# Half of the u slabs moved beside the v slabs, v products with tokens as rows, selection on 88 of 256 sums, gate matrix from slab 32

## The chip, the cores and the metric

The kernel runs on one core of a Trainium2 chip. The metric is the device time of one execution in microseconds; the profile of one execution gives the span from the first to the last instruction, which is a little shorter. PE is TensorE (PEld its weight load), DVE VectorE, ACT ScalarE, POOL GpSimd, SP SyncE.

## What is computed

A block for 512 tokens of width 1024. A convolution branch and an attention branch are gated, merged and added to x; then comes a mixture of 16384 small experts (the "PEER" layer). Only this second part is touched. Cut to it:

```python
q = (ht @ peer_wq).reshape(T, 8, 2, 128)
s = einsum('thpd,hpkd->thpk', q, peer_keys)            # two scores per head over 128 keys
sv, si = top_k(s, 16)
cand = (sv[..., 0, :, None] + sv[..., 1, None, :])     # 16 x 16 sums per token and head
cidx = si[..., 0, :, None] * 128 + si[..., 1, None, :]
top, pos = top_k(cand.reshape(T, 8, 256), 16)
eidx = take_along_axis(cidx, pos)                      # 128 experts per token
g = softmax(top)
a = gelu(einsum('td,thkd->thk', h, peer_u[eidx]))
out = einsum('thk,thkd->td', g * a, peer_v[eidx])
```

All in fp32, x and the outputs included.

## The kernel before

**Tokens in two groups.** For 384 tokens (three tiles of 128, ND) the experts are computed densely: every expert for every token, times a gate matrix that is zero where an expert isn't picked. For the last 128 tokens (tile 3, GT) the 128 picked rows of u and of v per token are gathered from memory: 256 gathers of one row per token, 512 KB each.

**A weight unit** is 128 x 1024 fp32 (512 KB). SP loads it into one of four slots of `stage`; ACT rounds it to fp32r (`round_unit`, L497, `w_hi`); POOL or DVE subtracts to get the low part (`split_unit`, L440 on POOL, L815 on DVE, `w_lo`); PE uses it and frees the slot. Each product is three matmuls, high x high, low x high and high x low. Four semaphores order this: a load waits for the split of the unit four before (`w_split`), a rounding for PE's use of the unit four before (`w_used`).

**u slabs** (`slab`, L1278 to L1280): 128 units of 128 experts. PE makes 24 matmuls (8 chunks of D x 3) of 384 columns, ACT applies gelu (L709) and writes 192 KB to the scratch `a_scratch` (the A spill).

**Beside them**: DVE selects (`topk`, L1069 to L1086): per token tile and head two lists of 16 by five scans over 128 columns each, then the 256 sums (L1081) and five scans over 256 columns. 32 such units run in the order of the heads. ACT takes the exponentials at slab 27, DVE turns positions into expert indices (`indices`, L1103 to L1140) for tile 3 first, PE transposes the lists behind slabs 32, 35 and 38. POOL splits up to slab 41.

**The gate matrix** is built from slab 40 on in six turns of 12 slabs, 64 tokens each: DVE makes one-hot rows for 8 tokens (`hot_batch`, L1180 to L1184, five operations), PE multiplies them (24 small matmuls, L1501), ACT copies the sums out (L741) and writes 2 MB of 16 KB pieces to `g_scratch` twice a turn. In the same turns, DVE makes 20 row dots (`dot`, L1145) from gathered u rows (POOL, L460, four row slots, an index copy L456 before each).

**v slabs** (`v_slab`, L1526 to L1528): 128 units. SP reads gate and A tiles for four slabs at a time (768 KB each, the gate tile in pieces of 512 bytes). DVE multiplies (`multiply`, L1213), ACT rounds (L761), DVE takes the low part (`coef_lo`, L1219). PE sums over all slabs in eight banks, one per chunk of D: 24 matmuls of 384 columns with v as weights. Beside them, one gathered v row per slab is added on DVE (L1245). At the end, tile 3's sum is transposed into the banks (L1541), scaled and added to x (L1257).

Every engine works off its own queue in order. Units are issued by loops whose bodies are written out by hand, so an engine that waits holds all that stands behind it.

## Time and profile before

| | us |
|---|---|
| median of 3 runs | 1783.68 (1782.01 to 1784.19) |
| the profiled execution | 1786.27 |
| its span | 1784.5 |
| PE busy | 1660.3 (93%) |
| DVE busy | 1420.8 (80%) |
| ACT, POOL busy | 695.1 (39%), 607.4 (34%) |
| moved by DMA | 443.82 MB, 249 GB/s on average |

Matmuls overlap, so a matmul's length is not its cost: the distance from start to start is. The same holds for short DVE operations that follow one another. In a list of starts, the difference of two starts is therefore used for the pace.

### The profile page before, as it was taken

The page shows a single profiled execution, that of the slowest core. Times are in us where ns is not written, and L with a number is a line of the kernel's source. Part 1 is how long each engine was busy: PE and PEld are TensorE (multiplying, and loading weights), DVE is VectorE, ACT ScalarE, POOL GpSimd, SP SyncE. Part 2 cuts the span into 40 slices and gives each one's busy share as a digit, 9 for nine tenths or more (in the row PEclk, how much of TensorE's full clock was granted, in tenths as well). Part 3 has the DMA queues.
Part 4 walks back from the last instruction along what each step waited for, and adds up shares of the span by engine and source line. Part 5 has one row for each costly group of instructions (what it writes and reads, how often), then busy time and mean ns, then how long its engine had stood idle before and what let it go on. Part 6 is the DMA issues. An engine that isn't in the chain of part 4 may idle for free.

```text
span 1784.5 us, 29098 instructions
## 1 busy us (share of the span) xinstructions
PE 1660.3 (93%) x9345; PEld 1510.1 (85%) x9345; DVE 1420.8 (80%) x2563; ACT 695.1 (39%) x987; POOL 607.4 (34%) x633
## 2 busy tenths in 40 slices
PE   2899889999899996899898899899999999999998
PEld 1675447887688996798898898899999999999998
DVE  7795646657599999988898898865888888888886
ACT  4331655233434333254454454443333333333331
POOL 2100000101234554555555555541333333333331
PEclk8999789999999998899999999999999999999999
DMA  7521114655322554488898998988999999999996
GB/s 248 175 95 36 60 41 152 222 187 189 118 83 96 178 170 131 153 290 329 320 338 335 336 335 322 357 300 318 341 343 352 349 338 350 354 336 349 354 339 227
DMA packets 182381, 443.82 MB, mean 249 GB/s; under 512 B 13728, under 2 KB 95776, under 8 KB 180656
## 3 DMA queue, kind: packets, MB, share of 16 engines
q1 hardware_dynamic: 118768, 234.91, 38.4%
q0 software_dynamic: 42784, 156.26, 23.6%
q10 hardware_dynamic: 20768, 51.89, 7.8%
q8 instruction: 33, 0.54, 0.1%
q14 instruction: 28, 0.23, 0.0%
HBM read 388.47 MB, written 54.53 MB: 248 GB/s over the span
## 4 chain that ended last, share of the span: by engine, by line
PE 61%; DVE 24%; DMA 7%; issue 4%; ACT 3%; DVEq 0%; POOL 0%; ACTq 0%; POOLq 0%; SPq 0%
PE bank L1528 10%; PE bank L1527 10%; PE bank L1526 10%; PE bank L1278 8%; PE bank L1279 7%; PE bank L1280 7%; DMA sb_x<-u_rows_dram,sb_scr 4%; DVE sb_scr L1081 2%; DVE sb_wide L1184 2%; DVE sb_x L1145 2%; DMA a_scratch<-sb_scr 2%; PE bank L1501 2%; PE bank L1389 1%; DVE sb_scr L829 1%; DVE sb_w_lo L815 1%
## 5 line engine op out<-in xcount | busy, mean ns | idle before, releaser
L1278 PE MATMUL bank<-sb_act_hi,sb_w_hi 128*128 128x384 f32 (+1 forms) x1424 | 511.8, 359 | 14.4 <-POOL sb_w_lo L440 13.6
L1279 PE MATMUL bank<-sb_act_lo,sb_w_hi 128*128 128x384 f32 (+1 forms) x1424 | 503.1, 353 | 0.0
L1280 PE MATMUL bank<-sb_act_hi,sb_w_lo 128*128 128x384 f32 (+1 forms) x1424 | 503.0, 353 | 0.0
L497 ACT ACTIVATE sb_w_hi<-sb_stage 128x1024 fp32r<-128x1024 f32 x324 | 342.3, 1057 | 377.0 <-PE bank L1528 329.4
L815 DVE TENSOR_TENSOR sb_w_lo<-sb_stage,sb_w_hi 128x1024 fp32r<-128x1024 f32 x266 | 324.4, 1220 | 98.8 <-ACT sb_w_hi L497 92.2
L1528 PE MATMUL bank<-sb_mix_hi,sb_w_lo 128*128 128x384 f32 x1024 | 342.0, 334 | 0.0
L1527 PE MATMUL bank<-sb_mix_lo,sb_w_hi 128*128 128x384 f32 x1024 | 342.0, 334 | 0.0
L1526 PE MATMUL bank<-sb_mix_hi,sb_w_hi 128*128 128x384 f32 x1024 | 342.0, 334 | 0.0
L1278 PEld LDWEIGHTS bank<-sb_act_hi,sb_w_hi 128*128 128x128 f32 x1424 | 271.9, 191 | 36.6 <-POOL sb_w_lo L440 15.0
L1279 PEld LDWEIGHTS bank<-sb_act_lo,sb_w_hi 128*128 128x128 f32 x1424 | 271.9, 191 | 15.2 <-issue 0.5
L1280 PEld LDWEIGHTS bank<-sb_act_hi,sb_w_lo 128*128 128x128 f32 x1424 | 270.8, 190 | 15.9
L456 POOL COPY sb_scr<-sb_scr 128x1 uint32 (+1 forms) x256 | 121.6, 475 | 384.0 <-DVE sb_scr L1245 252.2
L460 POOL DMA_INDIRECT sb_x<-u_rows_dram,sb_scr x128 | 161.8, 1264 | 103.4 <-POOL sb_scr L456 97.3
L440 POOL TENSOR_TENSOR sb_w_lo<-sb_stage,sb_w_hi 128x1024 fp32r<-128x1024 f32 x56 | 137.6, 2459 | 171.7 <-ACT sb_w_hi L497 148.3
L1528 PEld LDWEIGHTS bank<-sb_mix_hi,sb_w_lo 128*128 128x128 f32 x1024 | 192.2, 188 | 0.0
L1527 PEld LDWEIGHTS bank<-sb_mix_lo,sb_w_hi 128*128 128x128 f32 x1024 | 192.2, 188 | 0.0
L1526 PEld LDWEIGHTS bank<-sb_mix_hi,sb_w_hi 128*128 128x128 f32 x1024 | 192.2, 188 | 0.0
L460 POOL DMA_INDIRECT sb_x<-v_dram,sb_scr x128 | 146.5, 1145 | 101.7 <-POOL sb_scr L456 98.2
L1145 DVE CUSTOM_DVE_ANT_0 sb_x<-sb_x,sb_htok 128x1024 f32<-128x1024 f32 x128 | 153.3, 1218 | 23.4 <-DMA sb_x<-u_rows_dram,sb_scr 23.0
L1245 DVE SCALAR_TENSOR_TENSOR sb_scr<-sb_x,sb_scr 128x1024 f32<-128x1024 f32 x128 | 163.5, 1277 | 0.2
L1219 DVE TENSOR_TENSOR sb_mix_lo<-sb_scr,sb_mix_hi 128x384 fp32r<-128x384 f32 x128 | 71.5, 558 | 107.1 <-ACT sb_mix_hi L761 107.1
L741 ACT ACTIVATE sb_scr<-bank 128x512 f32<-128x512 f32 x96 | 101.0, 1150 | 142.5 <-PE bank L1501 142.5
(192 smaller groups left out, 1767.2 us busy)
## 6 DMA issues: line engine op xcount, KB each, us to landing
sb_stage<-u_dram SPq DMA_DIRECT2D x128, 512.0 KB, 3.9
sb_stage<-v_dram SPq DMA_DIRECT2D x128, 512.0 KB, 6.5
sb_stage<-w_front_dram SPq DMA_DIRECT2D x68, 512.0 KB, 3.3
a_scratch<-sb_scr ACTq DMA_DIRECT2D x128, 192.0 KB, 4.1
g_scratch<-sb_scr ACTq DMA_DIRECT2D x12, 2048.0 KB, 9.6
sb_scr<-g_scratch SPq DMA_DIRECT2D x32, 768.0 KB, 7.9
sb_scr<-a_scratch SPq DMA_DIRECT2D x32, 768.0 KB, 10.6
sb_scr<-w_ada_dram POOLq DMA_DIRECT2D x32, 512.0 KB, 4.4
```

Source lines behind the costliest of these rows:

```text
L440: nc.gpsimd.tensor_tensor(w_lo[:, slot, :], stage[:, slot, :], w_hi[:, slot, :].bitcast(F32), ALU.subtract).then_inc(w_split, 1)
L460: pool.indirect_dma_start(rows[:, b, :], None, table, bass.IndirectOffsetOnAxis(ap=idxc[:, b:b + 1], axis=0)).then_inc(row_in[b], 16)
L497: nc.scalar.activation(w_hi[:, slot, :], stage[:, slot, :], ACT.Copy).then_inc(w_round, 1)
L815: nc.vector.tensor_tensor(w_lo[:, slot, :], stage[:, slot, :], w_hi[:, slot, :].bitcast(F32), ALU.subtract).then_inc(w_split, 1)
L1145: nc.vector.tensor_tensor_reduce(rows[:, b, :], rows[:, b, :], htok[:, :], 1.0, 0.0, ALU.mult, ALU.add, dot4[:, b:b + 1]).then_inc(dot_ok, 1)
L1245: nc.vector.scalar_tensor_tensor(out=acc, in0=rows[:, b % 4, :], scalar=w3[:, bass.ds(r, 1)], in1=acc, op0=ALU.mult, op1=ALU.add).then_inc ...
L1278: nc.tensor.matmul(out, w_hi[:, slot, w], rhs_hi[:, dc, :], start=(i == 0), stop=False)
L1279: nc.tensor.matmul(out, w_hi[:, slot, w], rhs_lo[:, dc, :], start=False, stop=False)
L1280: last = nc.tensor.matmul(out, w_lo[:, slot, w], rhs_hi[:, dc, :], start=False, stop=(i == len(dcs) - 1))
L1526: nc.tensor.matmul(bank[m][:, 0:ND], w_hi[:, slot, w], mix_hi[:, c, 0:ND], start=first, stop=False)
L1527: nc.tensor.matmul(bank[m][:, 0:ND], w_hi[:, slot, w], mix_lo[:, c, 0:ND], start=False, stop=False)
L1528: last = nc.tensor.matmul(bank[m][:, 0:ND], w_lo[:, slot, w], mix_hi[:, c, 0:ND], start=False, stop=final)
```

## The change

- **Mixed steps.** Only 64 u slabs (EARLY) are computed ahead and spilled, and one more (FUSED). Then come 16 laps of 4 steps. A step has the v slab of an old u slab (its A read back), the next new u slab, and the v slab of the new one before (its gelu still on chip). SP's, ACT's, DVE's and PE's loops are rewritten for it (`lap_loads`, `lap_ops`).
- **v products** have the tokens as rows of the result: 128 tokens x 512 columns of D, the coefficients as weights, v as the moving side; 18 matmuls of 512 columns. Six banks hold the sums, two are for new u slabs. At the end the sums are copied to SBUF and transposed.
- **Gathers and dots** leave the gate stage. Eight row slots (the buffers of x and `wide`), the index column used in place, four gathers a step (two u rows, two v rows), eight dots ahead beside slabs 56 to 63; the gelu of the dots once a lap, eight at a time.
- **Selection** keeps 88 of the 256 sums (those whose ranks can be among the best 16), in three small adds; two units' second levels are interleaved. Tiles 0 and 1 first, with their lists; then 2 and 3. More small operations turn a position into two ranks.
- **Order.** Exponentials at slabs 6 and 27, lists behind slabs 12 and 14 and one behind the first gate turn; gate matrix from slab 32, in six turns of 4 slabs. POOL splits up to slab 33.
- **Gate scratch** is laid out by four experts: written in pieces of 512 bytes, read back as 6 KB per partition; the product reads it with a step of four words.

```diff
-EXP_SLAB = 27
-LIST_SLABS = (32, 35, 38)
-G_FIRST = 40
-G_UNITS = 12
+EARLY = 64
+STEPS = SLABS - EARLY
+CAND = ((0, 1, 16, 0), (1, 3, 8, 16), (4, 12, 4, 40))
+CANDS = 88
+EXP_SLABS = {6: (0, 1), 27: (2, 3)}
+LIST_SLABS = (12, 14)
+G_FIRST = 32
+G_UNITS = 4
 G_TURNS = ND // (2 * TB)
 G_LAST = G_FIRST + G_TURNS * G_UNITS
 POOL_FIRST, POOL_LAST = WQ0 + 2, FRONT + G_FIRST + 2
...
+LATE_LIST = DT - 1
...
+FUSED = FRONT + EARLY
+STEP0 = FUSED + 1
+LAP = 4
+LAPS = STEPS // LAP
+PICKS_LAP = PICKS // LAPS
+ROWS = 8
+EARLY_DOTS = PICKS_LAP
 C_RING = 8
-C_LEAD = 3
...
+            load(FUSED, FUSED % RING, u_d[EARLY:EARLY + 1]).then_inc(w_in[FUSED % RING], 16)
...
+                for k in range(LAP):
+                    unit_load(3 * k, v_d[bass.ds(lap * LAP + k, 1)])
+                    if k == 1 and not last:
+                        old_g(lap + 1, 1 - s, first)
+                        old_a(lap + 1, 1 - s, first)
+                    if not (last and k == LAP - 1):
+                        unit_load(3 * k + 1, u_d[bass.ds(lap * LAP + (EARLY + 1 + k), 1)])
+                    if first and k == 0:
+                        for i in range(2):
+                            sp.wait_ge(gw_out[i], 16 * G_TURNS)
+                        old_g(0, 0, True)
+                        old_a(0, 0, True)
+                        new_g(0, 0, True)
...
-            with pool.Fori(WQ0 // RING + 1, (FRONT + EARLY_SLAB) // RING) as turn:
+            with pool.Fori(WQ0 // RING + 1, (FRONT + G_FIRST) // RING) as turn:
                 for slot in range(RING):
                     split_unit(turn * RING + slot, slot)
+            for n in range(FRONT + G_FIRST, POOL_LAST):
+                split_unit(n, n % RING)
...
-                nc.gpsimd.tensor_copy(idxc[:, b:b + 1], idx3[:, which, bass.ds(k, 1)]).then_inc(col_ok, 1)
-                pool.wait_ge(col_ok, k + (which * PICKS + 1))
-
-                pool.nop(nofuse=True)
-                pool.indirect_dma_start(rows[:, b, :], None, table,
-                                        bass.IndirectOffsetOnAxis(ap=idxc[:, b:b + 1], axis=0)
-                                        ).then_inc(row_in[b], 16)
...
+                pool.indirect_dma_start(row(g), None, v_rows_d if which else u_rows_d,
+                                        bass.IndirectOffsetOnAxis(ap=idx3[:, which, k:k + 1], axis=0)
+                                        ).then_inc(row_in[g % ROWS], 16)
+
+            for g in range(EARLY_DOTS):
+                if g == 4:
+                    pool.wait_ge(g_ok, ND // 4)
+                gather(g, 0, g)
+            g = EARLY_DOTS
+            for step_ in range(STEPS):
+                for which in range(2):
+                    for k in range(2):
+                        pick = 2 * step_ + k + (0 if which else EARLY_DOTS)
+                        if pick < PICKS:
+                            gather(g, which, pick)
+                            g += 1
...
+                for tt in EXP_SLABS.get(q, ()):
+                    act.wait_ge(tk_ok, tt + 1)
+                    v = top[:, tt, :, :].rearrange("p h k -> p (h k)")
+                    nc.scalar.activation(v, v, ACT.Exp).then_inc(te_ok, 1)
...
-                        nc.scalar.activation(gb[:, s, :, o:o + 4].rearrange("p j t -> p t j"),
-                                             bank[j % 4][:, :].rearrange("p (t j) -> p t j", t=4),
+                        nc.scalar.activation(gb[:, s, :, o:o + 4, :].rearrange("p a t b -> p t a b"),
+                                             bank[j % 4][:, :].rearrange("p (t a b) -> p t a b", t=4, b=4),
                                              ACT.Copy).then_inc(g_cp, 1)
...
-                            act.dma_start(g_d[bass.ds(it * 2 + s, 1)].rearrange("a p n -> p (a n)"),
-                                          gb[:, s, :, :].rearrange("p j t -> p (j t)")).then_inc(gw_out[s], 16)
+                            act.dma_start(g_d[:, :, bass.ds(it * (8 * TB) + 4 * TB * s, 4 * TB)].rearrange("a p n -> p a n"),
+                                          gb[:, s, :, :, :].rearrange("p a t b -> p a (t b)")).then_inc(gw_out[s], 16)
...
+            for q in range(G_LAST, EARLY + 1):
+                slab(0, 4, q)
...
+            def c_high(idx, pos, unit):
+
+                act.wait_ge(c_mul, idx + 1)
+                act.wait_ge(w_used, unit - 3 * LAP + 1)
+                nc.scalar.activation(mix_hi[:, pos % C_RING, 0:ND], cf[:, pos % 2, :], ACT.Copy).then_inc(c_hi, 1)
...
+            def gelu_dots(lap, par):
+                act.wait_ge(row_used, lap * (2 * PICKS_LAP) + (EARLY_DOTS if isinstance(lap, int) and lap == 0 else EARLY_DOTS - 2))
+                nc.scalar.activation(g8, dot8[:, par, :], ACT.Gelu).then_inc(g8_ok, 1)
...
-            for h in range(PH):
-                for tt in range(TT):
-                    topk(tt, h)
...
+                    for a0, na, nb, off in CAND:
+                        a = sv[:, tt, 2 * h, a0:a0 + na].rearrange("p (k o) -> p k o", o=1).to_broadcast([P, na, nb])
+                        b = sv[:, tt, 2 * h + 1, 0:nb].rearrange("p (o k) -> p o k", o=1).to_broadcast([P, na, nb])
...
+                for part in range(5):
+                    for u_, (tt, h) in enumerate(units):
+                        v, ix = top[:, tt, h, :], pos[:, tt, h, :]
+                        dve.wait_ge(step, last[u_])
...
+                    link(nc.vector.tensor_copy(ranks[:, 0:2, :], ranku))
+                    r8, r4, rp = ranks[:, 0, :], ranks[:, 1, :], ranks[:, 2, :]
+                    link(nc.vector.tensor_scalar(r8, r8, -1.0, 0.0, ALU.add, ALU.max))
+                    link(nc.vector.scalar_tensor_tensor(out=r8, in0=r4, scalar=-6.0, in1=r8, op0=ALU.add, op1=ALU.max))
+                    mark(nc.vector.tensor_scalar(rstart, r8, 8.0, 8.0, ALU.mult, ALU.add))
+                    mark(nc.vector.tensor_scalar(rstart2, r8, 4.0, 24.0, ALU.mult, ALU.add))
...
+                                                 rstart.rearrange("p (h k) -> p h k", h=PH), ALU.subtract))
...
             dve.wait_ge(ro_ok, 1)
-            for at_ in range(TT):
+            for h in range(PH):
+                topk_pair([(0, h), (1, h)])
+            for tt in range(2):
+                below_top(tt)
+            for tt in range(2):
                 for part in range(3):
...
+                    indices(tt, part)
+            for tt in range(2, TT):
+                for h in range(0, PH, 2):
+                    topk_pair([(tt, h), (tt, h + 1)])
+                below_top(tt)
+            for tt in range(2, TT):
+                for part in range(3):
+                    indices(tt, part)
...
+            def old_product(idx, pos, turns, s, k):
+                dve.wait_ge(old_in[s], turns * 16)
+                dve.wait_ge(at_in[s], turns * 16)
+                c_product(idx, pos, a_old[s][:, k, :], g_old[s][:, :, k])
+
+            def new_product(idx, pos, turns, s, k, gelus):
+                dve.wait_ge(new_in[s], turns * 16)
+                dve.wait_ge(ge_ok, gelus)
+                c_product(idx, pos, ga[:, k % 2, :], g_new[s][:, :, k])
+
...
+                for k in range(LAP):
+                    idx = lap * (2 * LAP) + 2 * k
+                    split_at(3 * k + 2)
+                    new_product(idx + 1, 2 * k + 1, turns, s, k, lap * LAP + (EARLY + k + 1))
+                    take(2 * k)
+                    split_at(3 * k + 3)
+                    c_low(idx + 1, 2 * k + 1)
+                    if not (last and k == LAP - 1):
+                        if k < LAP - 1:
+                            old_product(idx + 2, 2 * k + 2, turns, s, k + 1)
+                        else:
+                            old_product(idx + 2, 2 * k + 2, turns1, 1 - s, 0)
+                    take(2 * k + 1)
+                    split_at(3 * k + 4)
+                    if not (last and k == LAP - 1):
+                        c_low(idx + 2, 2 * k + 2)
+                    if k == 0:
+                        dve.wait_ge(g8_ok, lap + 1)
+                        nc.vector.tensor_tensor(w8, w3[:, bass.ds(lap * PICKS_LAP, PICKS_LAP)], g8, ALU.mult
+                                                ).then_inc(w8_ok, 1)
+                        dve.wait_ge(w8_ok, lap + 1)
+                    add(2 * k)
+                    add(2 * k + 1)
...
+            def lists(tt):
+                pe.wait_ge(ijw_ok, tt + 1)
+                if tt == LATE_LIST:
+                    pe.wait_ge(g_cp, 2 * TB // 4)
...
+                    lists(LIST_SLABS.index(q))
...
+            pe.wait_ge(ijt_cp, 3 * LATE_LIST)
...
             g_turn(0, True)
+            lists(LATE_LIST)
...
+            for q in range(G_LAST, EARLY):
+                slab(0, 4, q)
...
+            def v_slab(n, slot, idx, c, first=False, final=False):
...
+                for half in range(2):
+                    w = slice(half * 512, half * 512 + 512)
+                    for tt in range(DT):
+                        out, t = bank[half * DT + tt][:, :], slice(tt * P, (tt + 1) * P)
+                        nc.tensor.matmul(out, mix_hi[:, c, t], w_hi[:, slot, w], start=first, stop=False)
+                        nc.tensor.matmul(out, mix_hi[:, c, t], w_lo[:, slot, w], start=False, stop=False)
+                        last = nc.tensor.matmul(out, mix_lo[:, c, t], w_hi[:, slot, w], start=False, stop=final)
...
-                    nc.tensor.matmul(bank[m][:, 0:ND], w_hi[:, slot, w], mix_hi[:, c, 0:ND], start=first, stop=False)
-                    nc.tensor.matmul(bank[m][:, 0:ND], w_hi[:, slot, w], mix_lo[:, c, 0:ND], start=False, stop=False)
-                    last = nc.tensor.matmul(bank[m][:, 0:ND], w_lo[:, slot, w], mix_hi[:, c, 0:ND], start=False, stop=final)
...
+                for k in range(LAP):
+                    idx, n = lap * (2 * LAP) + 2 * k, lap * (3 * LAP) + (STEP0 + 3 * k)
+                    slot = (STEP0 + 3 * k) % RING
+                    v_slab(n, slot, idx, 2 * k, first=(first and k == 0))
+                    end = last and k == LAP - 1
+                    if not end:
+                        new_slab(n + 1, (slot + 1) % RING, (k + 1) % 2, lap * LAP + (EARLY + k))
+                    v_slab(n + (1 if end else 2), (slot + (1 if end else 2)) % RING, idx + 1, 2 * k + 1, final=end)
...
+                out = bank[(m + 6) % 8]
+                for tt in range(DT):
+                    nc.tensor.transpose(out[:, tt * P:(tt + 1) * P], oend[:, tt, m * P:(m + 1) * P], ident)
+                nc.tensor.transpose(out[:, ND:T], acc[:, m * P:(m + 1) * P], ident).then_inc(t3_ok, 1)
...
-    g_d = nc.dram_tensor("g_scratch", (ND // TB, P, NKEY * TB), F32, kind="Internal").ap()
-    a_d = nc.dram_tensor("a_scratch", (SLABS, P, ND), F32, kind="Internal").ap()
+    g_d = nc.dram_tensor("g_scratch", (NKEY // 4, P, 4 * ND), F32, kind="Internal").ap()
+    a_d = nc.dram_tensor("a_scratch", (EARLY, P, ND), F32, kind="Internal").ap()
```

## Rows read from the trace of the kernel before

**Rows 1.** stretches: us; busy (instructions) of PE, PEld, DVE, ACT, POOL; clock, DMA share, GB/s
```profile
562.50:758.40 195.90, 173.32 (x970) 171.28 (x971) 187.90 (x553) 65.52 (x96) 104.99 (x47) 0.94 0.50 155
758.40:1243.70 485.30, 452.82 (x3266) 442.30 (x3265) 406.06 (x625) 224.16 (x276) 235.92 (x256) 0.97 0.89 328
1243.70:1776.00 532.30, 532.30 (x3072) 532.29 (x3072) 424.29 (x504) 184.65 (x251) 185.79 (x248) 1.00 0.93 335
```

**Rows 2.** waits of PE, 562.5 to 1243 us: total, times, longest
```profile
PE bank L1501 <- DVE sb_wide L1184: 32.5, 17, 3.9
...
PE bank L1486 <- DVE sb_wide L1130: 8.8, 1, 8.8
```

**Rows 3.** waits of ACT, 758.4 to 1181 us: total, times, longest
```profile
ACT sb_scr L709 <- DMA a_scratch<-sb_scr: 37.2, 13, 6.5
```

**Rows 4.** chain that ended last, one gate batch: start, us, what
```profile
818.54 1.38 PE bank L1501 x24
```

**Rows 5.** timeline of DVE at the end: start, us, engine, line, operation [idle before]
```profile
1776.40 5.36 DVE L1257 SCALAR_TENSOR_TENSOR sb_wide<-bank,sb_mod,sb_wide 128x512 f32<-128x512 f32 x8 [8.40 <-PE bank L1541]
```

**Rows 6.** timeline of PE, matmuls of 512 columns, six starts apart
```profile
352.05 0.39 PE L1278 MATMUL bank<-sb_act_hi,sb_w_hi 128*128 128x512 f32 x1
...
353.41 0.39 PE L1278 MATMUL bank<-sb_act_hi,sb_w_hi 128*128 128x512 f32 x1
```

**Rows 7.** chain that ended last, the adds of two selection units
```profile
597.93 2.48 DVE sb_scr L1081
...
610.42 2.46 DVE sb_scr L1081
```

**Rows 8.** timeline of DVE, one selection unit
```profile
490.41 0.49 DVE L1069 MAX8 sb_wide<-sb_scr 128x8 f32<-128x128 f32 x2
...
492.76 1.60 DVE L1081 TENSOR_TENSOR sb_scr<-sb_wide 128x256 f32<-128x256 f32 x1
...
496.77 0.29 DVE L1069 MAX8 sb_wide<-sb_scr 128x8 f32<-128x128 f32 x1
```

**Rows 9.** POOL's splits, 562 to 668 us: ns min/median/max, first and last start
```profile
L440 POOL TENSOR_TENSOR sb_w_lo<-sb_stage,sb_w_hi x25: 2389/2391/2407, 565.4 to 664.3; 128x1024 fp32r<-128x1024 f32 x25
```

**Rows 10.** copies of the key scores: ns min/median/max, first and last start
```profile
L685 ACT ACTIVATE sb_scr<-bank x16: 589/590/597, 472.8 to 561.9; 128x512 f32<-128x512 f32 x16
```

**Rows 11.** timeline of DVE, index lists of two tiles, first and next ones' starts
```profile
676.58 0.22 DVE L1103 TENSOR_SCALAR sb_wide<-sb_wide 128x128 uint32<-128x128 uint32 x1
...
677.64 0.75 DVE L1107 CAST sb_wide<-sb_wide 128x256 bf16<-128x256 uint32 x1
...
688.86 0.22 DVE L1103 TENSOR_SCALAR sb_wide<-sb_wide 128x128 uint32<-128x128 uint32 x1
...
712.63 2.44 DVE L1103 TENSOR_SCALAR sb_wide<-sb_wide 128x128 uint32<-128x128 uint32 x1
```

**Rows 12.** timeline of DVE, gate stage: split, one-hot batch, dots
```profile
760.53 1.22 DVE L815 TENSOR_TENSOR sb_w_lo<-sb_stage,sb_w_hi 128x1024 fp32r<-128x1024 f32 x1
761.67 0.69 DVE L1180 TENSOR_TENSOR sb_wide<-sb_scr 128x1024 bf16<-128x1024 bf16 x1
...
764.68 1.22 DVE L1145 CUSTOM_DVE_ANT_0 sb_x<-sb_x,sb_htok 128x1024 f32<-128x1024 f32 x1
...
765.82 1.22 DVE L1145 CUSTOM_DVE_ANT_0 sb_x<-sb_x,sb_htok 128x1024 f32<-128x1024 f32 x1
```

**Rows 13.** timeline of DVE, v stage: low part, row sum, product, split
```profile
1299.32 0.56 DVE L1219 TENSOR_TENSOR sb_mix_lo<-sb_scr,sb_mix_hi 128x384 fp32r<-128x384 f32 x1 [0.80 <-ACT sb_mix_hi L761]
1299.80 1.28 DVE L1245 SCALAR_TENSOR_TENSOR sb_scr<-sb_x,sb_scr 128x1024 f32<-128x1024 f32 x1
1300.99 0.55 DVE L1213 TENSOR_TENSOR sb_scr<-sb_scr 128x384 f32<-128x384 f32 x1
1301.46 1.22 DVE L815 TENSOR_TENSOR sb_w_lo<-sb_stage,sb_w_hi 128x1024 fp32r<-128x1024 f32 x1
```

**Rows 14.** DMA, 1250 to 1770 us
```profile
DMA packets 98727, 177.84 MB, mean 342 GB/s; under 512 B 4896, under 2 KB 66336, under 8 KB 98720
```

More of the change, by code:

```diff
@@ L366, in slab_load, with tile_free @@
+            def tile_free(lap, first):
                 if not first:
[L367 to L374 removed]
@@ L376, in _ @@
-            for s in range(2):
-                sp.wait_ge(gw_out[s], 16 * G_TURNS)
-            slab_load(0, 0, True)
-            def v_loads(half, s):
-                for slot in range(RING):
-                    load(half * RING + (VBASE + slot), slot, v_d[bass.ds(half * RING + slot, 1)]).then_inc(w_in[slot], 16)
-                if s is not None:
-                    slab_load(half + 1, s)
-            v_loads(0, None)
-            slab_load(1, 1, True)
-            with sp.Fori(0, SLABS // RING // 2 - 1) as tt2:
-                v_loads(tt2 * 2 + 1, 0)
-                v_loads(tt2 * 2 + 2, 1)
@@ new lines, in _ @@
+            lap_ops(0, 0)
+            with act.Fori(0, LAPS // 2 - 1) as j:
+                lap_ops(j, 1)
+                lap_ops(j, 2)
+            lap_ops(LAPS // 2 - 1, 1, last=True)
+            for half in range(2):
+                for tt in (0, 2):
+                    act.wait_ge(o_sum, half * DT + tt + 1)
+                    nc.scalar.activation(oend[:, tt, half * 512:half * 512 + 512], bank[half * DT + tt][:, :],
+                                         ACT.Copy).then_inc(o_cp[half], 1)
@@ L1084, in topk @@
-                link(nc.vector.match_replace(cand2, top[:, tt, h, 0:8], cand, LOWEST))
-                link(nc.vector.max(top[:, tt, h, 8:16], cand2))
-                link(nc.vector.max_index(pos[:, tt, h, 8:16], top[:, tt, h, 8:16], cand2))
-            for h in range(PH):
-                for tt in range(TT):
-                    topk(tt, h)
-            link(nc.vector.tensor_copy(small[:, 80:112].rearrange("p (t h) -> p t h", t=TT), top[:, :, :, 0]))
-            for tt in range(TT):
+                return last
@@ new lines, in accumulate, with c_product @@
+            def accumulate(slot, turns, seen, k):
+                dve.wait_ge(row_in[slot % ROWS], turns * 16)
+                if seen is None:
+                    dve.wait_ge(acc_zero, 1)
+                else:
+                    dve.wait_ge(row_used, seen)
+                nc.vector.scalar_tensor_tensor(out=acc, in0=row(slot), scalar=w8[:, k:k + 1], in1=acc,
+                                               op0=ALU.mult, op1=ALU.add).then_inc(row_used, 1)
+            def c_product(idx, pos, a, g):
+                if not isinstance(idx, int) or idx >= 2:
+                    dve.wait_ge(c_lo, idx - 1)
+                nc.vector.tensor_tensor(cf[:, pos % 2, :], a, g, ALU.mult).then_inc(c_mul, 1)
@@ L1254, in _ @@
+            lap_ops(0, 0)
+            with dve.Fori(0, LAPS // 2 - 1) as j:
+                lap_ops(j, 1)
+                lap_ops(j, 2)
+            lap_ops(LAPS // 2 - 1, 1, last=True)
+            for half in range(2):
+                dve.wait_ge(o_sum, half * DT + 2)
+                nc.vector.tensor_copy(oend[:, 1, half * 512:half * 512 + 512], bank[half * DT + 1][:, :]).then_inc(o_cp[half], 1)
             dve.wait_ge(x2_in, 16)
@@ L1492, in g_turn @@
                     slab(it, G_UNITS, G_FIRST + b)
+                    if b == 0 and not first:
+                        pe.wait_ge(ijt_cp, 3 * DT)
                     for t in [n * HB + k for n in share(TURN_BATCHES, b) for k in range(HB)]:
@@ new lines, in new_slab @@
+            def new_slab(n, slot, par, gelus):
+                pe.wait_ge(w_split, n + 1)
+                pe.wait_ge(ge_ok, gelus)
+                product(bank[6 + par][:, 0:ND], slot, range(DC), act_hi[:, :, 0:ND], act_lo[:, :, 0:ND]).then_inc(w_used, 1)
+            def v_slab(n, slot, idx, c, first=False, final=False):
+                pe.wait_ge(w_split, n + 1)
+                pe.wait_ge(c_lo, idx + 1)
+                for half in range(2):
+                    w = slice(half * 512, half * 512 + 512)
[4 more added lines that the diff above has]
+                        last = nc.tensor.matmul(out, mix_lo[:, c, t], w_hi[:, slot, w], start=False, stop=final)
+                        if final:
+                            last.then_inc(o_sum, 1)
+                if not final:
+                    last.then_inc(w_used, 1)
@@ new lines, in _, with lap_ops @@
+            new_slab(FUSED, FUSED % RING, 0, EARLY - 1)
+            pe.wait_ge(g_cp, ND // 4)
+            def lap_ops(j, off, first=False, last=False):
+                lap = j * 2 + off
+                for k in range(LAP):
+                    idx, n = lap * (2 * LAP) + 2 * k, lap * (3 * LAP) + (STEP0 + 3 * k)
[5 more added lines that the diff above has]
+                    v_slab(n + (1 if end else 2), (slot + (1 if end else 2)) % RING, idx + 1, 2 * k + 1, final=end)
```

431 lines of the change are left out of this document (212 added, 219 removed).

## The prediction

> **What bounds the kernel now.** I read the page first (PE is busy 93% of the span, so the question is where it is not at its own pace), then the stretches [rows 1], then what PE waits for [rows 2], then single instructions for the pace. From the first expert slab (562.5 us) three stages follow. In the last one PE does 128 v slabs of 24 matmuls in 532.3 us with no idle time: 4.159 us a slab, 0.1733 us for a matmul of 384 columns. That stage is PE's. Its DMA engines are 93% busy, and DVE 80%. At the same pace the u slabs would take 128 x 4.159 = 532.4 us, and the 48 batches of gate matmuls 48 x 1.38 = 66.2 [rows 4]. They take 195.9 + 485.3 = 681.2 us, so 82.6 us are lost there: 40 slabs are 166.4, so 29.5 in the first stretch; the other 53.1 in the second. In both DVE ends the waits: the selection with its index lists, then one-hots and row dots in one queue, with gathers at 328 GB/s beside them, and ACT waiting up to 6.5 us for its own spill [rows 3]. So the time is 562.5 + PE's work (532.4 + 66.2 + 532.3) + 82.6 lost + 8.5 from the last v matmul to the end [rows 5].
>
> **The change, part by part.**
>
> *V products the other way round.* 24 matmuls of 384 columns become 18 of 512. Six of those start 1.36 us apart [rows 6], 0.2267 each, whatever their operand, so a v slab costs 4.081 instead of 4.159 us: 128 x 0.078 = 10.0 us gained. The u slabs keep their form.
>
> *Selection.* Now two units take 12.48 us while POOL splits [rows 7] (597.93 to 610.42). The ten first-level scans take 2.35 us a unit, the add and five second-level scans 4.01, of which the add is 1.60 [rows 8]. After: 2 x 2.35 stays; ten scans of 88 columns at about 0.2 us (the pace of those over 128 columns; an estimate) 2.0 and 0.2 to drain; six small adds at about 0.15 (an estimate) 0.9; sum 7.8. The adds still meet POOL's splits (2.39 us each, every 4.16) [rows 9], so I take two POOL periods, 8.3. Bounds: 7.0, and 12.48 if the small adds wait as the large one does. The first eight pairs wait for their scores, the last of which are there at 562.5 [rows 10], so they end near 572 with the subtractions behind them.
>
> *Index lists.* One tile takes 12.3 us while POOL rests (676.58 to 688.86), 23.8 with five splits in it (688.86 to 712.63) [rows 11]: a POOL split adds its 2.4 us to DVE. Nine more small operations are added: 0.22 us (a shift) to 0.75 (a cast) each, so 2.0 to 6.8; I take 2.2, since most are of the shift's size, and leave out 0.6 that only one tile does: 13.9 us. Under steady splits DVE gets 1.77 of 4.16 us: 32.7 us a tile.
>
> *The first 33 slabs.* Tile 0 is listed at 572 + 33 = 605, before PE wants it behind slab 12 (616.6). Tile 1 would be ready at 637; PE waits for it from 625.3, POOL runs dry at 629, and DVE ends at 632.5: 7 us lost, 2 more by the lower clock that follows a stand (the first stretch was granted 0.94 [rows 1]). Tiles 2 and 3 are then selected, 8 x 8.3 = 66.6, to 700. ACT's exponentials sit at slab 27 and wait for that; queued behind them are the roundings from slab 31 on. PE gets there at 702 and goes on at 705.7: 3.8 lost and 1.7 by the clock. Two more index tiles (27.8 us, plus POOL's last three splits, 7.2) and the weight parts (2.2) keep DVE until 737.3; its first split and one-hot batch (1.14 + 3.01 [rows 12]) until 741.6. PE has stood since 715.8: 25.8 lost. That is more than now, since 32 slabs cover the selection and 40 did.
>
> *Gate matrix.* In the 24 slabs now with two batches each, DVE does 1.14 + 2 x 3.01 = 7.16 us, PE 4.16 + 2.76 = 6.92. DVE binds: 24 x 7.17 = 172, and 7 for the late list, its weight parts and PE's return from the lower clock. The last batch ends near 917.8. The dots and gathers, which now cost most of the 53.1, are gone from here. The gate write now goes in pieces of 512 bytes, with the A spill queued behind it on ACT's queue. I price that at nothing because the loads beside it fall (one 512 KB slab per 7.2 us, no gathers); if that cover fails, it is the 37.2 us of [rows 3].
>
> *Mixed steps.* Nine slabs more, 37.4 us, to 955.2; then 128 v slabs and 63 u slabs: 522.4 + 262.0 = 784.4. A step (one u, two v) is 12.32 us of PE. DVE per step, by starts of neighbours [rows 12, 13]: 3 splits x 1.14, 2 products x 0.47, 2 low parts x 0.48, 2 dots x 1.14, 2 row sums x 1.19: 9.98 us. Laid out in order, each split waits for ACT's rounding, and that for PE's slab four before; on that chain DVE stays 5 us ahead of PE, so I charge nothing. POOL has 4 gathers a step and eight row slots; a row is wanted two steps after its slot is free. SP's order changes: three tile loads stand between slab loads, and the wait for the gate writes stands ahead of the third v load, but those writes end some 15 us before. DMA: a lap of four steps moves 12 x 512 KB of slabs, 16 x 512 KB of rows, 3 x 768 KB of tiles, 17.04 MB in 49.3 us: 346 GB/s. The v stage before asks 1408 KB per 4.159 us, 347 GB/s, and gets it without a gap (342 measured inside it [rows 14]), two thirds of its packets below 2 KB; now all but the spill tile's are 4 KB or more. Half of the A spill, 25 MB both ways, is gone.
>
> One load I can't price from a like row: the product now reads the gate tile at every fourth word. It is between 0.47 us (as now; a read that costs less is excluded, since the operation is the same) and 1.1 us, by the cast that scatters 256 elements in 0.75 [rows 11] (384/256 x 0.75). I take 0.47, the nearest in shape; the upper end makes DVE 11.2 of 12.32, still covered. The Trainium skill (Advanced Engine Details and Errata, Memory Cachelines) says that SBUF is served in 16-byte lines and an access stream with a new line each time pays a penalty; that is this stride, and no row here has a DVE read like it. By that rule the price is nearer the upper end; by the row for a plain product it is nothing; the sum is the same.
>
> *End.* Three sums of tokens must be copied and transposed first: I add 0.4 to the 8.5 us.
>
> **Sum.** 955.2 + 784.4 + 8.9 = 1748.5 us span, against 1784.5: 36.0 less. Of these 10.0 are the v products; the losses fall from 82.6 to about 56. The profiled execution took 1786.3 us with 1.8 outside its span; the median of the runs, 1783.68, is 2.6 below it. I take the difference from the median: 1747.7.
>
> **Rivals.**
> *DVE's queue sets the mixed step (slower).* For: DVE waits in order, and in the v stage it stands 0.80 us a slab for ACT although it has time [rows 13]. If the strided product costs 1.1 (DVE 11.2) and two or three such waits per step can't be overlapped, a step is 12.8 to 13.6 us. It beats my gain from 12.32 + 36/64 = 12.88 on; at 13.6 it costs 64 x 1.28 = 82 against the forecast: 1830. Against: those waits exist because DVE is ahead of PE, and they shrink when it isn't. The rule on lines above speaks for this one.
> *DMA holds the mixed steps.* If the stage moves no more than the 335 GB/s of the whole v stage [rows 1], a lap takes 50.9 us, 16 x 1.6 = 25 more: 1773. For: rows are half of the bytes now, all from one queue. Against: fewer small packets.
> *The selection isn't shorter.* If a pair still takes 12.48 while POOL splits, the second eight end 33 us later, PE waits that much longer, and the time is 1781, no change. Against: most scans show no stretch beside POOL, only the add does.
>
> **Chances and range.** Forecast 0.66 (its own range 1726 to 1772: cost of the small operations 4 to 20, G stage, a few us of clock); DMA 0.12; selection or lists as slow as now 0.08; DVE in the mixed steps 0.14. About 0.2% (3.6 us) is what a measurement of this kernel tells from no change. Faster 0.80 (forecast, DMA, a little of the third), same 0.06, slower 0.14. The range goes from 1724 to 1788: down to shorter lists, up past the A spill's 37.2 (1785) and the third rival; what it leaves out is most of the slower case.
>
> **What would show it.** In the profile after: v matmuls 0.227 us apart; PE waits for the lists at slab 14 and, longest, before the first gate batch (25 us; if none, the selection is cheaper than I think); DVE without gaps in the gate stretch, 7.2 us a slab; in the mixed steps PE without gaps at 12.3 us, DVE near 81 to 90%, 346 GB/s. I am wrong if PE waits there for a DVE low part or a split: by DVE's own waits the first rival, by row or slab landings the second. A product over 1 us is the stride.

## The result, and the profile after

The changed kernel takes 1805.62 us (median of 4 runs, 1804.47 to 1806.54) against 1783.32 for the kernel before (4 runs, 1782.01 to 1784.19): a ratio of 1.0125, 95% interval 1.0108 to 1.0143. It is slower by 22 us, where the prediction had 36 us faster and a range up to 1788. The profiled execution has a span of 1803.6 us.

The stretches of the changed kernel, cut as the forecast cut them (columns as in [rows 1]): slabs 0 to 12 with the first eight pairs; the rest up to the first gate batch; the gate stage; up to the first v slab; the mixed steps.

```profile
559.50:645.90 86.40, 56.23 (x312) 55.91 (x312) 83.15 (x455) 24.24 (x32) 33.20 (x13) 0.82 0.31 100
645.90:783.10 137.20, 91.44 (x488) 90.17 (x486) 133.38 (x546) 32.90 (x50) 50.07 (x23) 0.84 0.35 108
783.10:954.00 170.90, 168.38 (x1708) 161.49 (x1708) 170.15 (x264) 85.38 (x144) 0.20 (x1) 0.99 0.76 243
954.00:1003.70 49.70, 38.52 (x220) 37.27 (x217) 20.82 (x28) 14.69 (x24) 14.73 (x12) 0.97 0.98 353
1003.70:1794.20 790.50, 790.47 (x3816) 697.50 (x3817) 684.81 (x829) 278.94 (x396) 296.17 (x240) 1.00 0.89 329
```

The gate stage (171 us, forecast 176) and the mixed steps (790.5, forecast 784.4, PE busy throughout) are near the forecast; the stretch between them takes 12 us more than its 37.4. Most of the loss stands ahead of all three: in the first two stretches DVE is busy to 96 and 97%, and PE stands for 76 of 224 us. The waits of PE from 550 us on, the four longest groups (total, times, longest), which answer to [rows 2]:

```profile
PE bank L1410 <- POOL sb_w_lo L478: 36.8, 2, 30.0
PE bank L1640 <- DVE sb_wide L1262: 26.5, 3, 24.8
PE bank L1611 <- DVE sb_scr L1204: 14.2, 2, 7.6
PE bank L1666 <- DVE sb_mix_lo L1304: 7.9, 1, 7.9
```

Forecast were 25.8 for the second, 7 for the third, 3.8 for the first and nothing for the last. The first names POOL, but POOL waits for ACT's roundings, and those are queued behind ACT's exponentials (L754), which wait for DVE's subtraction (L1157). Timeline of ACT:

```profile
586.39 1.28 ACT L754 ACT_TABLE_LOAD   x1
625.47 0.72 ACT L754 ACTIVATE sb_wide<-sb_wide 128x128 f32<-128x128 f32 x2 [37.80 <-DVE sb_wide L1157]
```

So the question is why DVE has the first two tiles selected at 625 and not at 572. The waits of DVE, 400 to 1100 us, have the answer in their first line; the second fence is the timeline of ACT, DVE and POOL around its end.

```profile
DVE sb_wide L1114 <- ACT sb_scr L723: 99.0, 1, 99.0
DVE sb_w_lo L860 <- ACT sb_w_hi L523: 39.1, 26, 10.6
```

```profile
559.48 1.90 ACT L723 ACTIVATE sb_scr<-sb_const 128x2048 bf16<-128x2048 f32 x1
...
561.41 0.49 DVE L1114 MAX8 sb_wide<-sb_scr 128x8 f32<-128x128 f32 x2 [99.04 <-ACT sb_scr L723]
...
562.47 2.40 POOL L478 TENSOR_TENSOR sb_w_lo<-sb_stage,sb_w_hi 128x1024 fp32r<-128x1024 f32 x1 [7.62 <-ACT sb_w_hi L523]
...
562.66 0.28 DVE L1118 MATCH_REPLACE8 sb_scr<-sb_wide,sb_scr 128x128 f32<-128x128 f32 x1
...
563.88 1.23 DVE L1136 TENSOR_TENSOR sb_scr<-sb_wide 128x16 f32<-128x16 f32 x3
```

DVE's first scan waits 99 us, and not for scores: for ACT's rank table (L723), the last thing that ACT does in the query stage, behind the copies of [rows 10]. Only the index lists read that table. In the kernel before, the wait for it stands behind the whole selection; the diff puts it ahead. The first score copies start at 472.8 us [rows 10], and at 490 the kernel before is in the middle of its scans [rows 8].

The last two lines are for later: a scan beside POOL's split (562.66) takes 0.28 us as anywhere, while three small adds take 1.23 us and end just behind the split (565.1 and 564.9; they take 0.39 while POOL stands).

### The profile page after: what moved, and what is told of

Its sections match the earlier page's. It is cut to its first block, busy times and chain, and to the rows that moved or that the text cites. A ratio compares the mean times of both kernels' runs of the same rounds, so it can differ in the third digit from the quotient of the medians.

```text
span 1803.6 us, 25809 instructions
## 1 busy us (share of the span) xinstructions
PE 1646.7 (91%) x8601; PEld 1408.3 (78%) x8601; DVE 1413.9 (78%) x2663; ACT 657.4 (36%) x1008; POOL 475.2 (26%) x369
## 4 chain that ended last, share of the span: by engine, by line
PE 73%; DVE 20%; DMA 3%; issue 2%; ACT 2%; DVEq 0%; POOL 0%; ACTq 0%; SPq 0%
PE bank L1410 11%; PE bank L1412 11%; PE bank L1411 11%; PE bank L1667 10%; PE bank L1668 10%; PE bank L1666 10%; DVE sb_wide L1262 2%; PE bank L1640 2%; PE bank L1521 2%; DVE sb_scr L874 1%; DVE sb_scr L1136 1%; DVE sb_scr L1194 1%; DMA sb_stage<-v_dram 1%; DMA a_scratch<-sb_scr 1%; DVE sb_wide L1122 1%
## 5 line engine op out<-in xcount | busy, mean ns | idle before, releaser
L523 ACT ACTIVATE sb_w_hi<-sb_stage 128x1024 fp32r<-128x1024 f32 x324 | 343.0, 1059 | 547.8 <-PE bank L1668 330.5
L1666 PE MATMUL bank<-sb_w_hi,sb_mix_hi 128*128 128x512 f32 x768 | 299.6, 390 | 7.9 <-DVE sb_mix_lo L1304 7.9
L1668 PE MATMUL bank<-sb_w_hi,sb_mix_lo 128*128 128x512 f32 x768 | 300.8, 392 | 0.0
L1667 PE MATMUL bank<-sb_w_lo,sb_mix_hi 128*128 128x512 f32 x768 | 300.6, 391 | 0.0
L1411 PEld LDWEIGHTS bank<-sb_act_lo,sb_w_hi 128*128 128x128 f32 x1424 | 270.2, 190 | 17.7 <-issue 0.5
L1666 PEld LDWEIGHTS bank<-sb_w_hi,sb_mix_hi 128*128 128x128 f32 x768 | 144.7, 188 | 36.9 <-issue 8.2
L1668 PEld LDWEIGHTS bank<-sb_w_hi,sb_mix_lo 128*128 128x128 f32 x768 | 144.5, 188 | 30.3
L1667 PEld LDWEIGHTS bank<-sb_w_lo,sb_mix_hi 128*128 128x128 f32 x768 | 144.6, 188 | 29.0
L499 POOL DMA_INDIRECT sb_wide<-v_dram,sb_scr x64 | 89.3, 1395 | 92.6 <-DVE sb_scr L1293 73.4
L499 POOL DMA_INDIRECT sb_x<-u_rows_dram,sb_scr x64 | 63.7, 995 | 182.2 <-DVE sb_scr L1283 151.6
L1300 DVE TENSOR_TENSOR sb_scr<-sb_scr 128x384 f32<-128x384 f32 x128 | 108.1, 845 | 4.3 <-DMA sb_scr<-a_scratch 4.3
L1640 PE MATMUL bank<-sb_wide,sb_scr 128*128 128x128 bf16 x1152 | 74.1, 221 | 26.5 <-DVE sb_wide L1262 26.5
```

The lines of the kernel that those rows point to most:

```text
L499: pool.indirect_dma_start(row(g), None, v_rows_d if which else u_rows_d, bass.IndirectOffsetOnAxis(ap=idx3[:, which, k:k + 1], axis=0)).th ...
L523: nc.scalar.activation(w_hi[:, slot, :], stage[:, slot, :], ACT.Copy).then_inc(w_round, 1)
L1300: nc.vector.tensor_tensor(cf[:, pos % 2, :], a, g, ALU.mult).then_inc(c_mul, 1)
L1411: nc.tensor.matmul(out, w_hi[:, slot, w], rhs_lo[:, dc, :], start=False, stop=False)
L1640: last = nc.tensor.matmul(bank[j % 4][:, (t % 4) * P:(t % 4 + 1) * P], hot_i[:, n % 2, t % HB // 2, :, t % 2], hot_w[:, n % 2, m, t % HB / ...
L1666: nc.tensor.matmul(out, mix_hi[:, c, t], w_hi[:, slot, w], start=first, stop=False)
```

## The experiments

**The wait put back behind the first pairs.**

```
-            dve.wait_ge(ro_ok, 1)
             for h in range(PH):
                 topk_pair([(0, h), (1, h)])
             for tt in range(2):
                 below_top(tt)
+            dve.wait_ge(ro_ok, 1)
```

> The changed kernel with one line moved: DVE's wait for ACT's rank table (the last thing ACT does in the query stage) stands behind the selection of tiles 0 and 1, ahead of their index lists, and no longer ahead of the selection. Everything else is as in the changed kernel. Theory (the moved wait): DVE's 99 us of idle time ahead of the first scan goes, the first eight pairs run beside the query stage and end near 572 us (625 in the changed kernel), and everything behind them in DVE's queue comes some 52 us earlier: first gate batch near 731 us (783), time 1748 to 1758 us. Rival 1 (the stages behind are what lost: the strided product, the mixed steps, the prologue): the time stays within 5 us of the changed kernel's 1805.6. Rival 2 (the gate matrix's start is bound by something else than the first pairs, POOL's splits above all, now that POOL doesn't stand): half of it or less, 1775 to 1795.

Measured: 1762.17 us (1760.37 to 1763.66), ratio to the kernel before 0.9893 (0.9875 to 0.9911). One line is worth 43 us, and turns the change from slower to faster. The time lies above the 1748 to 1758 that was expected, and outside what either rival gave. DVE's longest wait (470 to 1100 us), then PE's four longest (from 550 us):

```profile
DVE sb_wide L1114 <- ACT sb_scr L711: 44.4, 7, 13.4
```

```profile
PE bank L1640 <- DVE sb_wide L1262: 26.7, 3, 25.1
PE bank L1666 <- DVE sb_mix_lo L1304: 8.9, 1, 8.9
PE bank L1410 <- POOL sb_w_lo L478: 6.7, 1, 6.7
PE bank L1611 <- DVE sb_scr L1204: 5.1, 1, 5.1
```

What is left of the 99 us is seven waits for score copies (L711), 44.4 us in all, one of 13.4 and six of 5.2. The first pairs end at 572.8 us, the first gate batch is at 738.5 (forecast 741.6). Both rivals fall (the stages behind lose the time; half of the gain or less). The gain is 43 and not 52 since the late kernel gave something back: with PE standing, POOL stood too, and tile 1's list took 18.2 us there (653.4 to 671.6) against 28.1 here (599.4 to 627.5).

**The same line moved in the kernel before.**

```
+            dve.wait_ge(ro_ok, 1)
             for h in range(PH):
                 for tt in range(TT):
                     topk(tt, h)
...
-            dve.wait_ge(ro_ok, 1)
             for at_ in range(TT):
```

> The kernel before with that one line moved alone: DVE's wait for ACT's rank table ahead of all 32 selection units. Theory: the 13 units that the kernel before does ahead of the first expert slab start at 561 instead of 479 us, so the selection ends some 70 to 84 us later (less what POOL's standing gives back to DVE), PE stands for it, and the time is 1850 to 1870 us. Rival (the selection has slack, PE's other work covers it): within 10 us of 1783.

Measured: 1854.66 us (1850.70 to 1857.24), ratio 1.0406 (1.0381 to 1.0430): 73 us more than the kernel before beside it (1781.71), and inside the theory's 1850 to 1870. DVE's longest wait and PE's two longest here, then the same wait of DVE and PE's second in the kernel before:

```profile
DVE sb_wide L1069 <- ACT sb_scr L697: 98.5, 1, 98.5
```

```profile
PE bank L1278 <- POOL sb_w_lo L440: 84.6, 2, 83.4
PE bank L1501 <- DVE sb_wide L1184: 34.7, 15, 3.9
```

```profile
DVE sb_wide L1069 <- ACT sb_scr L685: 13.4, 1, 13.4
```

```profile
PE bank L1278 <- POOL sb_w_lo L440: 13.6, 3, 12.2
```

The same wait appears, 98.5 us long. The selection starts 82 us later (561.4 in place of 479.4) and ends 68 later (its last add is at 741.1 in place of 672.7), and PE's stand for it grows from 12.2 to 83.4, by 71 of the 73 us. So the line is the cause in either kernel, whatever else the change does. It costs less in the changed kernel, whose shorter selection waits for scores in any case: 44.4 of the 99.0 us are spent without the line too, against 13.4 of the 98.5 here.

**The stride of the product.**

```
-                c_product(idx, pos, a_old[s][:, k, :], g_old[s][:, :, k])
+                c_product(idx, pos, a_old[s][:, k, :], tiles[s][0][:, k * ND:(k + 1) * ND])
```

(and the same for the new tile)

> The changed kernel with the 128 products of the mixed steps reading 384 neighbouring words of the gate tile in place of every fourth word; the gates are then those of other keys, so this part of the computation is changed. It prices the stride alone. Theory: a product falls from 845 to about 550 ns, and the time stays within 2 us of the changed kernel's, since PE has no gap in the mixed steps. Rival (DVE's queue sets the mixed step): 12.41 us a step falls by up to 2 x 0.3 = 0.6 us, 38 us in all.

Measured: 1806.99 us (1802.80 to 1808.16), ratio 1.0144 (1.0125 to 1.0162): no change from the 1805.62 of the changed kernel. The products' groups in the mixed steps, in the changed kernel and then here:

```profile
L1300 DVE TENSOR_TENSOR sb_scr<-sb_scr 128x384 f32<-128x384 f32 x127 | 107.3, 845 | 0.0
```

```profile
L1300 DVE TENSOR_TENSOR sb_scr<-sb_scr 128x384 f32<-128x384 f32 x125 | 70.5, 564 | 0.0
```

The stride costs 0.28 us a product, two a step, and none of it is seen in the time: DVE is busy 684.81 of 790.5 us with it and 650.21 without, PE 790.5 either way. The Trainium skill (Advanced Engine Details and Errata, Memory Cachelines) has the direction right: reads that change the line each time are slower. The trace agrees, 0.85 us against 0.56.

**The exponentials later, the wait left where it was.**

```
-EXP_SLABS = {6: (0, 1), 27: (2, 3)}
+EXP_SLABS = {11: (0, 1), 27: (2, 3)}
```

> The changed kernel with ACT's exponentials of tiles 0 and 1 at slab 11 in place of slab 6, so that ACT goes on rounding slabs while DVE selects. Theory (DVE's queue is late, so PE's 30 us stand at slab 9 costs nothing by itself): the stand moves to the list behind slab 12, the first gate batch stays within 4 us of 783, and the time within 5 us of 1805.6. Rival (it is the roundings queued behind the exponentials that cost the time): some 20 to 30 us less, 1775 to 1785.

Measured: 1797.50 us (1796.88 to 1799.05), ratio 1.0089 (1.0070 to 1.0108): 8 us less than the changed kernel, between the two expectations. The stand did move to the lists, as the theory said:

```profile
PE bank L1611 <- DVE sb_scr L1204: 39.4, 2, 31.6
PE bank L1640 <- DVE sb_wide L1262: 26.3, 3, 24.7
```

But the first gate batch came at 776.5 and not 783.1. The difference is in tile 0's list: 17.6 us here (629.0 to 646.6), 27.8 in the changed kernel (625.6 to 653.4); 3.4 of the 10.2 are lost ahead of it, where the selection ends later. PE now stands while that list is made, so POOL has nothing to split. The timeline of DVE and POOL in the changed kernel shows what a split does to a list: the same multiplication (L1192), alone and beside one.

```profile
659.30 1.23 DVE L1192 TENSOR_TENSOR sb_scr<-sb_scr 128x2048 bf16<-128x2048 bf16 x1
...
662.50 1.23 DVE L1187 TENSOR_TENSOR sb_scr<-sb_wide,sb_scr 128x2048 bf16<-128x2048 bf16 x1
...
662.80 3.17 POOL L478 TENSOR_TENSOR sb_w_lo<-sb_stage,sb_w_hi 128x1024 fp32r<-128x1024 f32 x1 [11.70 <-ACT sb_w_hi L523]
663.76 3.30 DVE L1192 TENSOR_TENSOR sb_scr<-sb_scr 128x2048 bf16<-128x2048 bf16 x1
```

1.23 becomes 3.30 us, and the split itself 3.17 in place of 2.40, while the scan above stayed at 0.28. The times look like turns and not like two that slow each other: L1187, begun 0.3 us ahead of the split, keeps its 1.23 us, the split ends 0.8 us later than alone, and L1192 ends 1.1 us after the split (665.97 and 667.06). The Trainium skill (SBUF — State Buffer, Who interferes with whom) tells operations apart in the same way: an instruction of DVE with two inputs in SBUF contends with one of GpSimd that reads SBUF, and one with at most one such input, outside the two-port modes, doesn't. The trace agrees: 3.30 us for the two-input multiplication, 0.28 for the one-input scan. So where PE stands does matter, through what POOL does meanwhile; the theory for this run lacked that. The run with the exponentials at slab 31, two below, puts that to the test.

**The first tiles earlier.** From here on with the wait put back. The four lines are taken out of `lap_loads`, where they stood behind the first u load of the mixed steps.

```
+            for i in range(2):
+                sp.wait_ge(gw_out[i], 16 * G_TURNS)
+            old_g(0, 0, True)
+            old_a(0, 0, True)
             load(FUSED, FUSED % RING, u_d[EARLY:EARLY + 1]).then_inc(w_in[FUSED % RING], 16)
             lap_loads(0, 0, first=True)
```

> The kernel of the moved wait (1762.2 us), and SP issues the first lap's old gate tile and old expert tile ahead of slab 64's load in place of behind the first u load of the mixed steps. There they were issued at 940.5 and 941.2 us, landed 15 to 19 us later, and PE stood 8.9 us ahead of the first v slab. Theory (SP's order is what makes them late): issued some 11 us earlier they land before PE wants them, the stand falls under 2 us, the time to 1752 to 1756 us. Rival (the DMA engines, 1.00 busy in that stretch, are what makes them late): the slab loads behind the tiles come late instead, PE stands as long for them, and the time stays within 3 us of 1762.

The issue times in that expectation are a misreading: the rows at 940.46 and 941.15 are the second lap's tiles. The first lap's were issued at 935.97 and 936.48, so that this edit brings them forward by 6 us (to 929.7 and 930.1), not 11. Timeline of SP with the wait put back:

```profile
935.97 0.41 SPq L386 DMA_DIRECT2D sb_scr<-g_scratch  x1
936.48 0.38 SPq L399 DMA_DIRECT2D sb_scr<-a_scratch  x1
...
940.46 0.56 SPq L386 DMA_DIRECT2D sb_scr<-g_scratch  x1
941.15 2.16 SPq L399 DMA_DIRECT2D sb_scr<-a_scratch  x1
```

Measured: 1757.75 us (1756.54 to 1760.20), ratio 0.9858 (0.9841 to 0.9875): 4.4 us less. PE's waits from 900 to 1000 us:

```profile
PE bank L1409 <- ACT sb_scr L734: 3.9, 1, 3.9
PE bank L1409 <- DVE sb_w_lo L859: 1.8, 2, 1.1
```

The 8.9 us for the low part are gone, and 3.9 have come up in another place: there PE waits for ACT, which stands for its own spill (16.1 us in five waits, 905 to 1005 us). From the last gate batch to the first v slab are now 46.9 us in place of 49.2. The time is that of neither expectation, and each had part of it: the order of SP's queue made the tiles late, and where the DMA engines are busy throughout (97% in that stretch), other transfers still hold PE.

**The last exponentials at slab 31.**

```
-EXP_SLABS = {6: (0, 1), 27: (2, 3)}
+EXP_SLABS = {6: (0, 1), 31: (2, 3)}
```

> As the kernel with the first tiles earlier, and the exponentials of tiles 2 and 3 at slab 31 in place of slab 27. Theory (a POOL split costs the index lists its own time, and the scans little): PE no longer stands 6.7 us at slab 31, POOL's last three splits (2.4 to 3.2 us each) fall beside the scans of tile 3 and no longer beside the lists of tile 2, and the first gate batch comes 5 to 8 us earlier than 738; the time is 5 to 8 us less than that of the kernel with the first tiles earlier. Rival (the stand only moves, from slab 31 to the first gate batch): within 2 us of it.

Measured: 1752.44 us (1749.29 to 1753.92), ratio 0.9826 (0.9812 to 0.9840), 5.3 us less than the run before it. PE's longest wait:

```profile
PE bank L1639 <- DVE sb_wide L1261: 30.7, 3, 29.1
```

The 6.7 us ahead of slab 31 are gone and the stand ahead of the gate is 4 us longer, so the stand did move, as the rival said. But the first gate batch is at 731.8 in place of 738.3: POOL's last split is now at 692 us, beside scans, and the lists of tiles 2 and 3 take 27.9 us (696.6 to 724.5), two times 14.0, in place of 33.8 (697.2 to 731.0) with three splits in them. That is the theory's mechanism, and its size: 5.9 us for three splits, with 5 to 8 expected.

**The gate matrix from slab 36.**

```
-G_FIRST = 32
+G_FIRST = 36
...
-                dot(b, 1, 0, b)
+                for d in range(b * EARLY_DOTS // (EARLY - G_LAST), (b + 1) * EARLY_DOTS // (EARLY - G_LAST)):
+                    dot(d, 1, 0, d)
```

> As the kernel with both, and the gate matrix from slab 36 in place of 32, its eight early dots now two a slab, since only four slabs and slab 64 lie between the last gate batch and the first v slab. Theory: four more slabs cover DVE's lists, so PE's stand ahead of the first gate batch falls from about 25 us by 16.6 less what four more POOL splits add to the lists (up to 9.6): 7 to 16 us gained there; but the gate write (14 us to landing) and the first tiles behind it (15 us) are covered by 20.8 us of slabs in place of 37.4, so 8 to 15 us are lost ahead of the first v slab. In all within 8 us of the kernel before it, on either side. Rival (the cover ahead of the gate matrix is all that counts, as the forecast took it): 10 to 16 us less.

Measured: 1752.38 us (1751.22 to 1753.93), ratio 0.9826 (0.9811 to 0.9842): no change. PE's waits show both sides of the exchange (from 550 us on):

```profile
PE bank L1640 <- DVE sb_wide L1261: 21.9, 3, 20.3
...
PE bank L1410 <- ACT sb_scr L734: 15.8, 1, 15.8
```

The stand ahead of the gate is 20.3 in place of 29.1 us, 8.8 gained. From the last gate batch (913.3) to the first v slab (951.8) are 38.5 us with five slabs of 4.16 in them, 17.7 lost; in the run before this one 46.7 us with nine slabs, 9.3 lost: 8.4 given back. SP waits for the gate write until 928.3, 15 us after the last gate batch, with the load of slab 64 behind it; ACT waits 17.6 us for that load, and PE for ACT. The 14 us to landing in the expectation are the middle of two writes, 9.5 and 19.0 us; the one that SP waits for is the second of them, 13.9 us here. The rival, which is the forecast's view that slabs ahead of the gate are what is missing, falls.

## Why the prediction was wrong, point by point

The forecast's own dates beside those of three kernels, us of the span:

| | forecast | changed kernel | wait put back | and first tiles, exponentials at 31 |
|---|---|---|---|---|
| first eight pairs done | 572 | 625.6 | 572.8 | 570.0 |
| tile 0 listed | 605 | 653.4 | 599.4 | 596.6 |
| tile 1 listed | 632.5 | 671.6 | 627.5 | 624.7 |
| tiles 2, 3 selected | 700 | 742.1 | 697.4 | 696.6 |
| first gate batch | 741.6 | 783.1 | 738.5 | 731.8 |
| last gate batch ends | 917.8 | 954.0 | 909.9 | 902.6 |
| first v slab | 955.2 | 1003.7 | 959.1 | 949.3 |
| span | 1748.5 | 1803.6 | 1758.6 | 1747.5 |

**The step that failed** is one sentence: "The first eight pairs wait for their scores, the last of which are there at 562.5 [rows 10], so they end near 572 with the subtractions behind them." They wait for something else: ACT's rank table, which is there at 561.4, so that they end at 625.6. The diff has the line with that wait as an unchanged context line, with the old loops gone above it and the new ones below it, and I read the new loops as if they stood where the old ones had. The working then charged the lists, which need the table, and never named the wait. The first gate batch is 41.5 us later than forecast, of the 55.1 by which the span exceeds the forecast, and putting the one line back moves it by 44.6. No rival had it: all three were of later stages or of the selection's length, and the range ended where they did.

**The first v slab** is the second miss: 37.4 us from the last gate batch were forecast, 49.7 are measured, and 49.2 with the wait put back, where 8.9 are the stand for the first low part. Two steps priced at nothing fail here. One is the last gate write with the A spill queued behind it ("I price that at nothing because the loads beside it fall"). With the wait put back, the first eleven of the twelve writes took 8.8 us to land (median) and the last 19.0. DMA moves 242 GB/s in the gate stage and 361 behind it, where a slab takes PE 4.16 us again and the gathers are back; that this is what makes the last write slow was not tested. The other is the order of SP's loads ("three tile loads stand between slab loads"), which took the landing of tiles and slabs for nothing, although slabs, tiles, gathered rows and the spill share that stretch at 353 GB/s, with the DMA engines 98% busy. The chain that ended last, with the wait put back, has both, as the spill behind the gate write and the load of a v slab:

```profile
912.06 18.39 DMA a_scratch<-sb_scr
...
937.81 19.03 DMA sb_stage<-v_dram
...
956.87 0.34 ACT sb_w_hi L523
...
957.83 0.52 ACT sb_mix_hi L787
```

DVE had made the first product by 954.7 (its tile came at 953.8), but ACT's rounding of it (L787) is queued behind the rounding of that v slab (L523). SP's order is worth 2.3 of the 11.8 us, by the run with the first tiles earlier; no run divides the rest.

**The mixed steps** came out 5.9 us longer than forecast (790.3 from the first v matmul to the last), a size: from 1250 to 1700 us the v matmuls start 0.2278 us apart on average and the u matmuls 0.1745, not 0.2267 and 0.1733, which is 4.3 us over the stage. All of it lies behind the changes of kind, in the first nine matmuls behind u slabs and the first six behind v slabs; the others start 0.2267 and 0.1733 apart. So the v products are worth 128 x (24 x 0.1733 - 18 x 0.2278) = 7.5 us, not 10.0. The rest is lost at its start. Behind the stand of 7.9 us the granted clock is 0.50, the lower of its two levels, for the first 4 us (columns as in [rows 1]), and matmuls start 0.427 us apart and not 0.227:

```profile
1003.70:1007.70 4.00, 3.97 (x9) 3.15 (x10) 4.00 (x6) 1.23 (x2) 0.81 (x1) 0.50 1.03 411
```

With the first tiles earlier no stand is right ahead of the first v slab, and the stage takes 788.3 us. PE has no gap inside it, so the two rivals for this stage (DVE's queue, DMA) are out: DVE is at 87%, inside the 81 to 90 given, and DMA moves 344 GB/s (1010 to 1700 us) for 346.

**The product** is 0.85 us long. The forecast's 0.47 is a distance of starts, and by starts it is 0.75 (0.47 without the stride): between the ends of 0.47 and 1.1 and away from the end I took. The sentence that the sum is the same held, as the run without the stride shows.

**Held:** a pair in 8.3 us beside splits (572.9 to 581.2, add to add, in the changed kernel); a list without splits 14.0 us for 13.9; the last stand ahead of the gate 25.1 for 25.8; 171.4 us in the gate stage for 176.2, its writes costing PE nothing inside it. A list beside splits took 26.4 and 28.1 us with the wait put back and not 32.7, and the eight pairs of tiles 2 and 3 took 69.9 and not 67.5, so that the first gate batch came near its forecast in part by errors that cancel. With the one line put back the forecast is 10.1 us short of the span, made up of 11.8 ahead of the first v slab, 5.6 in the mixed steps and 0.6 at the end, less 3.1 gained by the first gate batch and 4.8 in the gate stage. So most of the change's parts do near what they were priced at, and the order of one line took more than all of them gave (43 us against 20).

The shortest times are those of the last column, 1752.44 us, and of the same kernel with the gate matrix from slab 36, 1752.38: 0.9826 of the kernel before.

## What to carry to other kernels

Read the place of every wait from the new file and not from the diff: for the first instruction of each moved block, list all the waits ahead of it on its engine, and date the event that each one stands for. A wait that sits in front of work that doesn't need it can cost up to the time by which it holds that work back (here 53 us, of which 43 reached the end), and it does so quietly: the line with the longest idle time on an engine that is otherwise late is the first to look at, whatever engine the stalled one names. When a stand is moved, look at what another engine does or doesn't do meanwhile, because that decides what the work beside it costs.

## What the runs showed of the hardware

- Where a POOL split and one of DVE's list operations overlapped (631 to 638 and 662 to 667 us of the changed kernel), the one that began later took longer: up to 3.30 us for 1.23 on DVE, 3.17 for 2.40 on POOL in the pair shown, where scans of 128 words keep their 0.28. Moving three splits from the lists to the scans was worth 5.3 us with the same work.
- Reading 384 words at a step of four words costs DVE 0.85 us against 0.56 for neighbours.
- When v and u slabs alternate, matmuls start 0.5 to 0.7% further apart on average than in a stage of one kind, all of it in the first six to nine behind a change of kind.
- The last of twelve equal scratch writes of 2 MB took 19.0 us to land, the eleven before it 8.8 (median, with the wait put back).
- Behind a stand of 7.9 us PE ran at a granted clock of 0.50 for 4 us, and the first v slab took 2 us longer for it.
